# Seven of eight chunks of the recurrent q and k projection as three fp32r products instead of one fp32 product

### What does this kernel compute?

```python
def in_projection(x, norm_g, w_in):
    z = jnp.einsum('btd,dp->btp', rms_norm(x, norm_g), w_in)
    ...
aq, ak, av, mqk, mv, mg, mo = in_projection(xp, norm1_g[li], w_in[li])
...
    xcat = jnp.concatenate([conv_buf.astype(mqk.dtype), mqk], axis=1)
    conv = conv_b + conv_w[0] * xcat[:, 0:T]
    for j in range(1, CONV_W):
        conv = conv + conv_w[j] * xcat[:, j:j + T]
    qk = jax.nn.silu(conv)
```

### What was edited?

Before, every chunk multiplies `hT` and the weights `wr` in fp32. After, chunk 0 stays so; for chunks 1 to 7 each operand is split into a part rounded to fp32r and the rest, also in fp32r, and three products are summed in PSUM: high by high, high weights by the rest of h, rest of the weights by high h. ScalarE writes the rounded parts (`h1_high` in 8 tiles, `wm_high` per chunk, in a ring of three buffers), GpSimd subtracts to get the rests (`h1_low` in 8 tiles, `wr_low` in place over the weights). TensorE waits for each tile of `h1_low` in the first half of chunk 1, and per chunk for its rounded weights and their rest. The load of `Cs` on GpSimd's queue now waits for the last chunk.

```diff
+    h1_high = put("h1_high", [P, KT, NT], F32R, D0 + HT)
+    h1_low = put("h1_low", [P, KT, NT], F32R, D0 + HT + 20480)
+    wm_high = [put(f"wm_high{b}", [P, KT, P], F32R, at) for b, at in enumerate(
+        (D0 + HT + 51360, D0 + HT + 55456, k0 + 8256))]
...
+    wr_low = [put(f"wr_low{b}", [P, KT, 512], F32R, W0 + 16384 * b) for b in range(2)]
...
         def _(pool):
+            def memory_weights_rest(c):
+                cols = slice(c % 4 * P, (c % 4 + 1) * P)
+                pool.wait_ge(wm_rounded, c)
+                pool.tensor_tensor(wr_low[c // 4][:, :, cols], wr[c // 4][:, :, cols], wm_high[c % 3][:, :, :].bitcast(F32),
+                                   ALU.subtract).then_inc(wm_rest, 1)
...
+            for m in range(KT):
+                pool.wait_ge(h1_rounded, m + 1)
+                pool.tensor_tensor(h1_low[:, m, :], hT[:, m, :], h1_high[:, m, :].bitcast(F32), ALU.subtract
+                                   ).then_inc(h1_rest, 1)
+                if m in (3, 5, 7):
+                    memory_weights_rest(m // 2)
+            for c in range(4, 8):
+                memory_weights_rest(c)
...
-            pool.wait_ge(h_done, KT)
+            arrived(pool, ("mqk", 7, 1))
             pool.dma_start(Cs[:, :, :], I["C0"]).then_inc(c_in, 16)
...
+            def memory_weights_rounded(c):
+                w = weights_arrived(act, f"mqk{c // 4}")
+                if c >= 4:
+                    arrived(act, ("mqk", c - 3, 1))
+                A(wm_high[c % 3][:, :, :], w[:, :, c % 4 * P:(c % 4 + 1) * P], ACT.Copy).then_inc(wm_rounded, 1)
+
+            for k in range(KT):
+                act.wait_ge(h_done, k + 1)
+                A(h1_high[:, k, :], hT[:, k, :], ACT.Copy).then_inc(h1_rounded, 1)
+                if k in (3, 5, 7):
+                    memory_weights_rounded(k // 2)
             act.wait_ge(ax_done, 1)
...
             A(lfm[:, :], lfm[:, :], ACT.Ln, bias=1.0).then_inc(ln_done, 1)
+            for c in range(4, 8):
+                memory_weights_rounded(c)
...
                 for f in range(2):
                     bk = claim(pe, ("mqk", c, f))
-                    product(bk[:, 0:HALF], [(w[:, k, (c % 4) * P:(c % 4 + 1) * P], hT[:, k, halves[f]])
-                                            for k in range(KT)], ("mqk", c, f))
+                    if c == 0:
+                        product(bk[:, 0:HALF], [(w[:, k, cols], hT[:, k, halves[f]]) for k in range(KT)], ("mqk", c, f))
+                        continue
+                    pe.wait_ge(wm_rounded, c)
+                    for k in range(KT):
+                        if c == 1 and f == 0:
+                            pe.wait_ge(h1_rest, k + 1)
+                        for n, hs in enumerate((h1_high, h1_low)):
+                            pe.matmul(bk[:, 0:HALF], wm_high[c % 3][:, k, :], hs[:, k, halves[f]],
+                                      start=(k == 0 and n == 0), stop=False)
+                    pe.wait_ge(wm_rest, c)
+                    for k in range(KT):
+                        mm = pe.matmul(bk[:, 0:HALF], wr_low[c // 4][:, k, cols], h1_high[:, k, halves[f]],
+                                       start=False, stop=(k == KT - 1))
+                    made(mm, ("mqk", c, f))
```

More of the change, by code:

```diff
@@ L418, in trunk_and_peer @@
         "ones_set sq_done h_done head_squares ax_done ln_done lf_done m_done enm_done")
+    h1_rounded, h1_rest, wm_rounded, wm_rest = sems("h1_rounded h1_rest wm_rounded wm_rest")
     conv_done, silu_done, kscaled, conv_out = sems("conv_done silu_done kscaled conv_out")
```

### Where does the old version spend its time?

The page is one execution under the profiler, slowest core; times in us unless marked ns, Lnnn a source line. Parts: engine busy times, 40 slices in busy tenths (PEclk is TensorE's granted clock), DMA queues, the critical chain, the costliest instruction groups (busy, mean ns, idle before and its releaser), DMA issues.

```text
span 1488.0 us, 24983 instructions
## 1 busy us (share of the span) xinstructions
PE 1471.1 (99%) x9696; PEld 1281.1 (86%) x9696; DVE 1144.4 (77%) x2499; ACT 594.5 (40%) x984; POOL 450.9 (30%) x433
## 2 busy tenths in 40 slices
PE   9999999999999999999999999999999999999999
PEld 7834444788888999999999999999999899999998
DVE  8729885676799899856777777525379799999995
ACT  2003125510223533454555555535344344444442
POOL 0000214412056576510000000000277567766530
PEclk9999999999999999999999999999999999999999
DMA  5243373402321155655888888887799999999992
GB/s 206 76 109 140 106 276 115 172 1 89 122 99 65 58 171 177 231 194 187 274 279 284 284 282 275 273 290 261 286 412 405 408 413 417 414 416 411 409 397 93
DMA packets 143237, 356.21 MB, mean 239 GB/s; under 512 B 26696, under 2 KB 100832, under 8 KB 128528
## 3 DMA queue, kind: packets, MB, share of 16 engines
q1 hardware_dynamic: 127232, 310.04, 57.4%
q0 software_dynamic: 15600, 44.50, 8.3%
q10 hardware_dynamic: 288, 0.07, 0.0%
HBM read 283.23 MB, written 71.25 MB: 238 GB/s over the span
## 4 chain that ended last, share of the span: by engine, by line
PE 86%; DVE 9%; DMA 3%; ACT 1%; issue 1%; SPq 0%; DVEq 0%; ACTq 0%
PE psum L2129 31%; PE psum L2181 27%; PE psum L1790 21%; PE psum L2150 4%; DMA v_raw<-in_v 1%; DMA qrow<-d_q 1%; PE psum L1932 1%; PE psum L2011 1%; DVE u_a L1549 1%; PE psum L1796 0%; DVE kprod L1216 0%; PE psum L1950 0%; DVE sSc L1217 0%; PE psum L1849 0%; PE psum L1901 0%
## 5 line engine op out<-in xcount | busy, mean ns | idle before, releaser
L2129 PE MATMUL psum<-h_h,u_g 128*128 128x260 f32 x2048 | 417.4, 285 | 2.7 <-DVE u_a L1549 2.6
L2129 PE MATMUL psum<-h_y,u_a 128*128 128x260 f32 x2048 | 409.5, 282 | 0.0
L2181 PE MATMUL psum<-w_h,v_g 128*128 128x448 f32 x1024 | 376.0, 367 | 0.9 <-DVE w_y L1728 0.9
L2181 PE MATMUL psum<-w_y,v_a 128*128 128x448 f32 x1024 | 373.8, 365 | 0.0
L2129 PEld LDWEIGHTS psum<-h_h,u_g 128*128 128x128 f32 x2048 | 314.1, 188 | 3.5 <-DVE u_a L1549 2.8
L2129 PEld LDWEIGHTS psum<-h_y,u_a 128*128 128x128 f32 x2048 | 315.3, 188 | 0.0
L1549 DVE TENSOR_TENSOR u_a<-u_raw,u_g 128x1024 fp32r<-128x1024 f32 x128 | 151.3, 1226 | 141.0 <-ACT u_g L980 140.9
L792 POOL DMA_INDIRECT t_dots<-d_acts,t_lists x72 | 112.4, 1562 | 426.6 <-DMA d_acts<-act_f 404.9
L2181 PEld LDWEIGHTS psum<-w_h,v_g 128*128 128x128 f32 x1024 | 192.2, 188 | 18.5 <-DVE v_a L1722 1.3
L2181 PEld LDWEIGHTS psum<-w_y,v_a 128*128 128x128 f32 x1024 | 192.3, 188 | 15.3
L1722 DVE TENSOR_TENSOR v_a<-v_raw,v_g 128x1024 fp32r<-128x1024 f32 x128 | 156.5, 1223 | 50.9 <-ACT v_g L1010 50.7
(11 more groups left out here) (399 smaller groups left out, 1716.5 us busy)
## 6 DMA issues: line engine op xcount, KB each, us to landing
u_raw<-in_uT SPq DMA_DIRECT2D x64, 1024.0 KB, 7.5
v_raw<-in_v SPq DMA_DIRECT2D x32, 2048.0 KB, 15.2
d_act<-act_f SPq DMA_DIRECT2D x32, 896.0 KB, 10.8
d_gate<-stage SPq DMA_DIRECT2D x14, 2048.0 KB, 12.0
a_in<-d_act SPq DMA_DIRECT2D x32, 896.0 KB, 7.3
g_in<-d_gate SPq DMA_DIRECT2D x32, 896.0 KB, 10.1
wr<-in_w SPq DMA_DIRECT2D x13, 2048.0 KB, 8.2
kv<-in_ck SPq DMA_DIRECT2D x24, 256.0 KB, 8.3
```

The lines of the kernel that those rows point to most:

```text
L2129: mm = pe.matmul(upair[n % 2][:, cols], w, hs[:, k, cols], start=(k == 0 and x == 0), stop=(k == KT - 1 and x == 1))
L2181: mm = pe.matmul(ybank[m][:, 0:DENSE], w, z[g % 2][:, c, :], start=(q == 0 and x == 0), stop=(last and x == 1))
```

### How fast was the old version?

| what | value |
|---|---|
| median of three runs | 1492.38 us |
| the profiled execution's own time | 1489.78 us |
| its span | 1488.0 us |
| PE busy | 1471.1 us (99%) |
| DVE busy | 1144.4 us (77%) |
| ACT busy | 594.5 us (40%) |
| POOL busy | 450.9 us (30%) |
| granted PE clock | full in all 40 slices |

### What was predicted before the run?

TensorE was taken to bound the chunk stretch. Saving 11.5 us less a 5.6 us wait left 6 to 7 us; a 9 us loss from engines taking turns, weighed above that, gave net 6 us lost: 1498 us, range 1485 to 1504.

### Did it help?

Run time went up by 1.0%.

The changed kernel takes 1506.14 us (median of four runs, 1504.99 to 1507.05), beside 1491.12 us for the kernel before in the same comparison: the ratio is 1.0101, with a 95% interval of 1.0083 to 1.0118. It is 15.0 us slower. The profiled execution of the changed kernel has a span of 1503.7 us.

A forecast was written before the change was run, and what follows sets the result against it.

The forecast's parts named there:

- the disturbance and its path: rstd chain on VectorE beside GpSimd's subtractions: engines take turns, rstd some 15 us later, first chunk taken out near 42 us.
- the ring of banks: Five PSUM banks hold TensorE in the chunk stretch: last chunk ends near 80 us instead of 70.9, 9 us lost.
- the chain behind: VectorE chain hanging on ScalarE's zk copy at 106.85 us: passes the expected net loss of 6 us on in full.
- other delay: At chunk 1, TensorE can't pass the first half before 27 us, though chunk 0 ends at 21.7: 5.6 us lost.
- the weighing: Loss with engines taking turns weighed above the undisturbed case: net loss of 6 us expected; slower by over 0.2% given 0.56.
- the disturbed case: VectorE and GpSimd take turns during the rstd chain; last chunk ends near 80 us instead of 70.9, 9 us lost.
- the undisturbed case: Chunks 1 to 7 without engine disturbance: 11.5 us of TensorE time saved, 5.6 us lost waiting, 6 to 7 us left.
- A split product of 260 columns: In chunks 1 to 7, priced at 112 ns from the expert part; 48 make a changed chunk, 5.4 us.
- the prediction's own price: For the changed chunks on TensorE: 112 ns per product, 48 products or 5.4 us per chunk.
- opposite outcome: VectorE and GpSimd hinder each other little, VectorE keeps pace: 1486 us; faster by over 0.2% given 0.27.

### Why the prediction had the side right and the size wrong

The prediction was 1498 us in a range of 1485 to 1504; the kernel took 1506.14 us beside 1491.12 us. It called for a loss of 6 us; the loss is 15.0 us.

**The main cause.** While GpSimd subtracts, VectorE's operations from SBUF to SBUF wait for it, above all those with two SBUF operands. Eight of the nine such operations of the rstd chain took 1.66 to 2.76 us instead of 0.70, one with a single SBUF operand ahead of them 1.41 instead of 0.43, three operations of the convolution of chunk 0 took 6.33 us instead of 2.32, and one of the short operations around the decay scans 2.76 instead of 0.68. Against the kernel before this is 12.3 us at rstd, 4.0 us and 2.1 us, and it brings the taking out of chunk 2 from 42.39 to 60.78 us. TensorE shares five PSUM banks with it and could go on with chunk 4 only at 61.26 us. The experiment that shows it: with GpSimd filling zeros for nearly as long, reading no tile, and all else kept, the kernel took 1489.86 us beside 1492.85 us for the kernel before (ratio 0.9981), and the last chunk ended at 67.38 us instead of 83.66. The reverse shows it too: with all products in fp32 again and only the rounding and the subtractions kept, and no wait of TensorE for their results ahead of a chunk, the kernel took 1509.43 us beside 1492.85.

The Trainium skill's page "SBUF — State Buffer", section "SBUF: two separate sides", says that VectorE and GpSimd arbitrate for one pair of ports by an exclusive lock, held for the whole operation, and that a VectorE operation with two SBUF inputs takes it only against a GpSimd operation that reads SBUF. The runs agree: 2.76 us against a subtraction, 0.99 to 1.42 us against copies, 0.70 us against fills. The same section of the Trainium skill also says that a VectorE operation in a two-port mode contends with any GpSimd operation. Operations of one operand took 1.02 us instead of 0.34 and 1.15 instead of 0.43 beside fills, and 1.41 instead of 0.43 and 2.47 instead of 0.55 beside subtractions, which is in line with that; no row shows an operation's mode.

**Right: the disturbance and its path.** The prediction took one row of the trace before, a VectorE product of 1.40 us beside three GpSimd operations instead of 0.43 us alone, and let the two engines take turns. It called those three subtractions; in the kernel they are additions of a mask, which also read two tiles. It put the last tile of the rest at 33 us, rstd 15 us later and the first chunk's taking out at 42 us. Measured were about 30.0 us, 12.3 us and 39.37 us. It named the ring of banks as what hands this on to TensorE, and the chain behind as what passes it to the end; zk, the copy at which that chain hangs, comes 12.7 us later, just as the last chunk does. The prediction's other delay, TensorE's wait for the rests at chunk 1, was put at 5.6 us and measured 5.4 us, but nothing of it is left at the end: TensorE waited for the banks after it.

**Wrong: the weighing, and the disturbed case itself.** The prediction added up two cases: an undisturbed one with a gain of 6 to 7 us, and a disturbed one in which the last chunk ends at 80 us, 9 us late. The step "I weigh this above the undisturbed case and expect a net loss of 6 us" failed first. A row had already shown the engines hindering each other, and in the changed kernel every operation of the rstd chain that met a subtraction waited. An average of two mechanisms is the time of neither. But the weighing is only 3 of the 9 us that are missing between 6 and 15.0. The disturbed case alone would have given about 1501 us, still too little: its last chunk came at 83.66 us, 12.7 us late and not 9. The remaining 2.3 us (3.0 us between the two profiled executions) come behind this stretch (see Open).

**Two terms mis-sized in the disturbed case.** A split product of 260 columns was put at 0.112 us: 31% of 1488 us, divided by the 4096 products of the expert part. But that share is of the chain that ended last, and the chain reaches these products only at 548.61 us, when 272 of them are done. The chain before, where it reaches them (start us, us, what):

```profile
548.61 102.03 PE psum L2129 x848
```

That is 0.120 us each, and so it is in the changed kernel, 1.92 us for sixteen. Over the 168 products of the last seven half chunks that is 1.3 us; over the whole `mqk` part the saving is 9.0 us of TensorE time (5.76 us for a changed chunk) and not 11.5. And the half chunk behind TensorE's wait of 5.4 us took 3.84 + 1.28 = 5.12 us instead of 2.88, at the lower granted clock; the prediction had no term for this. With idle products in the waits the last chunk ended at 81.62 us instead of 83.66. The two, 1.3 and 2.2 us, are about the step from 80 to 83.66 us.

That they fit so well is partly luck. Taken back from 80 us by seven half chunks at the prediction's own price (18.8 us), TensorE would have gone on at 61.2 us, and it did at 61.26. But the first chunk was to be taken out near 42 us and was at 39.37, so the way from there was put 2.7 us too short, and the two errors cancel.

**The gain that was there.** The split does shorten TensorE's work: with the same disturbance, the last chunk ended at 87.08 us with fp32 products and at 83.66 us with split ones. With GpSimd filling instead of subtracting, the kernel was 3.0 us faster than before (3.5 us at the last chunk of the profiled execution). The prediction put the undisturbed case at 6 to 7 us, and its opposite outcome at 1486 us.

**Open.** This compares one profiled execution of each kernel, whose spans differ by 15.7 us. Of these, 12.7 stand at the last chunk and 12.1 at the expert part's wait below. Another 1.8 us follow there: both kernels have the same wait of TensorE, 2.64 and 2.67 us long, and only the execution of the changed kernel ran at the lower clock behind it (granted clock 0.66 in the 5 us around, 1.00 in the kernel before). Then a gather of `v_raw` for the experts is 1.0 us longer, and the products behind it take 292.51 us instead of 291.70. Why these last two differ, no run shows. The first products behind the wait, from the timelines of before and after:

```profile
548.61 0.50 PE L2129 MATMUL psum<-h_h,u_g 128*128 128x260 f32 x2 [2.64 <-DVE u_a L1549]
```

```profile
560.67 0.80 PE L2176 MATMUL psum<-h_h,u_g 128*128 128x260 f32 x2 [2.67 <-DVE u_a L1582]
```

The gather in the two chains, before and after:

```profile
1154.47 20.66 DMA v_raw<-in_v
```

```profile
1168.38 21.64 DMA v_raw<-in_v
```

The wait of TensorE was there in the profiles of the four experiments too. The low clock followed it in three (fp32 products, waits filled, copies) and not in the one with fills, and the kernel with copies reached it no later than the kernel before. So it looks like a matter of the single execution, but one profile of each kernel can't settle that.

### What carries over to other kernels?

GpSimd is idle in a stretch, but not free: before moving work to it, look at what VectorE does at that time, and price each VectorE operation from SBUF to SBUF, those with two operands above all, at its own time plus the rest of the GpSimd operation it meets. That matters most where VectorE empties a small ring of PSUM banks, since its delay then becomes TensorE's. If a trace shows such a hindrance once, take the disturbed case as the case, not as one of two to be averaged, and add a low-clock term for the work behind each long wait of TensorE that the delay makes. And a share of the chain that ended last is not the time of all instructions of a line: divide it by the count in the chain, or take a row of the chain with its own count.

### What did the runs show of the hardware that wasn't expected?

- As long as GpSimd's operation reads SBUF, the size of the hindrance follows its length rather than how many tiles it reads: a copy of one tile (0.58 us) made a 0.70 us operation 0.99 us long, a subtraction of 520 elements 1.67 us, and one of 1024 elements 2.75 us.
- GpSimd itself lost little: subtractions of 1024 elements took 2.74 us in the mean against 2.43 us for the shortest, those of 520 elements 1.56 us in the mean against 1.29 us in the kernel before.
- Fills, which read nothing, left operations of two SBUF operands at 0.70 us but stretched some of one operand, from 0.34 us to as much as 1.02 us and from 0.43 to 1.15 us.
- Subtractions held up operations of one SBUF operand too: 1.41 us instead of 0.43, and 2.47 instead of 0.55 with all products in fp32. The two that take the sums of squares out of PSUM ran beside a subtraction in their usual 0.89 us.
- After a wait of TensorE of 5.4 us, 16 products of 260 columns took 3.84 us instead of 1.92, and with idle products in the wait 2.17.
